# A mixture-of-experts layer on TensorE: gate and up of narrow visits with tokens stationary on column quarters, and weights in 2 KB packets

## The diff under test

The ring's pieces are now four blocks of 128 rows by 512 columns in place of eight by 256, so a row of a piece is 2 KB and not 1 KB, for all weights; where a product needs all 1024 rows it waits for two pieces. The first four pieces of an expert are released together, and the next four together. Dense products take 512 columns where they took 256. A visit of at most 96 tokens has a routine of its own: gate and up have 32 tokens stationary on each column quarter and 256 weight columns moving, in six rounds (3 groups of 32 tokens for each half of the columns); VectorE copies each round's sums to SBUF, PE transposes them back, and VectorE and ScalarE go on from there with 96 columns. All four pieces of the down-projection are released at its end.

```diff
-        ring = sb("ring", [P, RING, KD, PIECE])
+        ring = sb("ring", [P, RING, KQ, HALF])
...
         def columns(w, first):
-            return w[:, first:first + PIECE].rearrange("(k p) n -> p k n", p=P)
+            return [w[q * KQ * P:(q + 1) * KQ * P, first:first + HALF].rearrange("(k p) n -> p k n", p=P) for q in range(2)]
...
-                w, first = (w_gu, (i // 2) * PIECE + (i % 2) * D) if i < 8 else (w_down, (i - 8) * PIECE)
-                return w[bass.ds(e, 1), :, first:first + PIECE].rearrange("a (k p) n -> p (a k) n", p=P)
+                w, first = (w_gu, (i // 4) * HALF + (i // 2 % 2) * D) if i < 8 else (w_down, (i - 8) // 2 * HALF)
+                at = (i % 2) * KQ * P
+                return w[bass.ds(e, 1), at:at + KQ * P, first:first + HALF].rearrange("a (k p) n -> p (a k) n", p=P)
...
-                                    sp.wait_ge(S["pair_summed"], v * FT + 2 * (i // 2 + 1))
+                                    sp.wait_ge(S["pair_summed"], v * FT + 4 * (i // 4 + 1))
...
+                    both_ready = (v * 4 + 4, v * 4 + 4) if width <= 96 else (v * 4 + 3, v * 4 + 4)
+                    weigh_rows(0, [half(6), half(7)], both_ready, layout(width), early=True).then_inc(S["y_made"], 2)
...
+            def narrow_visit(v):
+                link.loop(v, LINKS_PER_VISIT)
+                e = dve.value_load(v_int[0:1, 0, bass.ds(v, 1)], min_val=0, max_val=NE - 1)
+                dve.wait_ge(S["y_made"], v * 4 + 4)
+                V.tensor_copy(here[:, :, :], look[:, :, :])
+                link(V.tensor_copy(bias_e[:, :], bgu[:, bass.ds(e, 1), :].rearrange("p a j -> p (a j)")))
+                write_list(v + 1)
+
+                def copy_raw(u):
+                    dve.wait_ge(S["raw_summed"], v * 6 + (u + 1))
+                    V.tensor_copy(raw_sb[:, u % 2, :], bank[u % 2][:, 0:PIECE]).then_inc(S["raw_copied"], 1)
+
+                def turned(j, up):
+                    parts = bank[2 + j % 2][:, 0:3 * P].rearrange("p (r q t) -> p q r t", r=3, q=4)
+                    return parts[:, 2 * up + j // 2 % 2, :, :]
+
+                def grouped(buf, j):
+                    return buf[:, j % 2, 0:96].rearrange("p (r t) -> p r t", r=3)
+
+                for u in range(4):
+                    copy_raw(u)
+                for j in range(FT):
+                    if j == 2:
+                        copy_raw(4)
+                    if j == 4:
+                        copy_raw(5)
+                        read_list(v + 1)
+                        take_rows(v)
+                    if j % 4 == 0:
+                        dve.wait_ge(S["raw_turned"], v * 6 + (3 * (j // 4) + 3))
+                    V.tensor_scalar(grouped(g_buf, j), turned(j, 0), bias_e[:, j:j + 1], LIMIT, ALU.add,
+                                    ALU.min).then_inc(S["g_made"], 1)
+                    V.tensor_scalar(grouped(u_buf, j), turned(j, 1), bias_e[:, FT + j:FT + j + 1], LIMIT + 1,
+                                    ALU.add, ALU.min).then_inc(S["pair_read"], 1)
+                    if j >= 1:
+                        finish_pair(v, j - 1, 96)
+                    dve.wait_ge(S["pair_read"], v * FT + (j + 5))
+                    V.scalar_tensor_tensor(out=t_buf[:, j % 2, 0:96], in0=u_buf[:, j % 2, 0:96], scalar=1.0 - LIMIT,
+                                           in1=g_buf[:, j % 2, 0:96], op0=ALU.max, op1=ALU.mult).then_inc(S["t_made"], 1)
+                finish_pair(v, FT - 1, 96)
+                y_out(v, 96)
...
-                    for i in range(4):
-                        w = piece(OUT + i)
-                        ins = product(wide[0][:, i * PIECE:(i + 1) * PIECE], ((mixT[k][:, t * P:(t + 1) * P], w[:, k, :]) for k in range(KD)))
+                    for i in range(2):
+                        w = both(OUT + 2 * i)
+                        ins = product(wide[0][:, i * HALF:(i + 1) * HALF], ((mixT[k][:, t * P:(t + 1) * P], w(k, 0, HALF)) for k in range(KD)))
...
-                    if j % 2 == 0:
-                        pe.wait_ge(piece_loaded[j], v * 16 + 16)
-                        pe.wait_ge(piece_loaded[j + 1], v * 16 + 16)
                     pe.wait_ge(S["pair_read"], v * FT + (j + 1))
                     if j < 2:
                         pe.wait_ge(S["y_made"], v * 4 + 2)
                     for half_p in range(2):
-                        w = ring[:, ring_slot(2 * (j // 2) + half_p)]
-                        ins = product(bank[j % 4][:, half_p * SLOTS:half_p * SLOTS + max(n, P)],
-                                      ((w[:, k, (j % 2) * P:(j % 2 + 1) * P], xT[:, k, 0:max(n, P)]) for k in range(KD)))
+                        for k in range(KD):
+                            i = 4 * (j // 4) + 2 * half_p + k // KQ
+                            if j % 4 == 0 and k % KQ == 0:
+                                pe.wait_ge(piece_loaded[i], v * 16 + 16)
+                            ins = M.matmul(bank[j % 4][:, half_p * SLOTS:half_p * SLOTS + max(n, P)],
+                                           ring[:, ring_slot(i), k % KQ, (j % 4) * P:(j % 4 + 1) * P], xT[:, k, 0:max(n, P)],
+                                           start=k == 0, stop=k == KD - 1)
...
+            def narrow_visit(v):
+
+                def raw_products(u):
+                    h, r = u // 3, u % 3
+                    pe.wait_ge(S["raw_copied"], v * 6 + (u + 1))
+                    for k in range(KD):
+                        for q in range(4):
+                            i = 4 * h + 2 * (q // 2) + k // KQ
+                            if r == 0 and k % KQ == 0 and q % 2 == 0:
+                                pe.wait_ge(piece_loaded[i], v * 16 + 16)
+                            ins = M.matmul(bank[u % 2][32 * q:32 * q + 32, 0:PIECE], xT[:, k, 32 * r:32 * r + 32],
+                                           ring[:, ring_slot(i), k % KQ, (q % 2) * PIECE:(q % 2 + 1) * PIECE],
+                                           start=k == 0, stop=k == KD - 1)
+                    ins.then_inc(S["raw_summed"], 1)
+
+                def turn_raw(u):
+                    h, r = u // 3, u % 3
+                    pe.wait_ge(S["raw_copied"], v * 6 + (u + 3))
+                    if r == 0:
+                        pe.wait_ge(S["pair_read"], v * FT + 4 * (h + 1))
+                    for c in range(2):
+                        ins = M.transpose(bank[2 + c][:, r * P:(r + 1) * P], raw_sb[:, u % 2, c * P:(c + 1) * P], ident[:, :])
+                        if r == 1 and c == 0:
+                            ins.then_inc(S["pair_summed"], 4)
+                    ins.then_inc(S["raw_turned"], 1)
+
+                pe.wait_ge(S["x2_made"], v * 4 + 4)
+                for u in range(6):
+                    raw_products(u)
+                    if u >= 1:
+                        turn_raw(u - 1)
+                    if u == 3:
+                        pe.wait_ge(S["y_made"], v * 4 + 4)
+                        make_list(v + 1)
+                gathered(v + 1)
+                following = pe.value_load(v_int[0:1, 1, bass.ds(v + 1, 1)], min_val=0, max_val=CLASSES)
+                turn_next(v, 96, following, (0, 1))
+                turn_raw(5)
+                pe.wait_ge(S["gather_ready"], v + 2)
+                def down_part(step, ks):
+                    bank_q, col = step // 2, (step % 2) * PIECE
+                    for k in ks:
+                        if step != 1:
+                            pe.wait_ge(S["act_made"], v * FT + (k + 1))
+                        for quad in range(4):
+                            token, s = (quad, step) if quad < 3 else (step, 3)
+                            i = 8 + 2 * (s // 2) + k // KQ
+                            if k % KQ == 0:
+                                pe.wait_ge(piece_loaded[i], v * 16 + 16)
+                            ins = M.matmul(half(6 + bank_q)[32 * quad:32 * quad + 32, col:col + PIECE], actT[:, k, 32 * token:32 * token + 32],
+                                           ring[:, ring_slot(i), k % KQ, (s % 2) * PIECE:(s % 2 + 1) * PIECE],
+                                           start=k == 0, stop=k == FT - 1)
+                    return ins
+
+                down_part(0, range(0, KQ))
+                down_part(2, range(0, KQ))
+                turn_next(v, 96, following, (2, 3))
+                down_part(0, range(KQ, FT))
+                down_part(2, range(KQ, FT))
+                down_part(1, range(FT)).then_inc(S["y_summed"], 4)
```

More of the change, by code:

```diff
@@ L51 @@
 PIECE = 256
+KQ = 4
 SLOTS = 256
@@ L257, in decoder_layer @@
         n_vis = sb("n_vis", [P, 1], I32)
+        raw_sb = sb("raw_sb", [P, 2, PIECE])
         settled_v = sb("settled_v", [1, 1])
@@ L281, in decoder_layer @@
             list_made list_summed gather_ready gathered_a gathered_b x2_turned x2_made
-            pair_summed g_made pair_read t_made s_made act_made y_summed y_made
+            pair_summed raw_summed raw_copied raw_turned g_made pair_read t_made s_made act_made y_summed y_made
```

(69 more changed lines are left out.)

## What the kernel has to compute

```python
def expert_block(args):
    tok, e = args
    xb = h_ext[tok]
    gu = xb @ w_gu[e] + b_gu[e]
    gate = jnp.minimum(gu[:, :D_FF], SWIGLU_LIMIT)
    up = jnp.clip(gu[:, D_FF:], -SWIGLU_LIMIT, SWIGLU_LIMIT)
    act = (up + 1.0) * (gate * jax.nn.sigmoid(SWIGLU_ALPHA * gate))
    return act @ w_down[e] + b_down[e]
```

## Where the time went without the edit

| what | value |
| --- | --- |
| time, median of 3 (lowest to highest) | 2405.28 us (2404.74 to 2406.74) |
| the profiled execution's own time, and its span | 2403.8 us, 2402.1 us |
| PE busy (share of the span) | 2288.4 us (95%) |
| DVE busy, ACT busy | 1078.4 us (45%), 447.7 us (19%) |
| DMA rate, mean of the span | 210 GB/s |
| DMA rate, mean of 800 to 1100 us | 326 GB/s |
| PE busy in each 40 us from 800 to 1120 us | 40.00 us |
| granted PE clock from 760 to 2000 us | 1.00 |
| visits of at most 96 tokens (count of the L1120 form 96x512 from wide) | 9 |
| first start of L1120, the scaling of a visit's output | 792.9 us |

### Profiler output for the unedited kernel

The page is one execution under the profiler, slowest core; times in us unless marked ns, Lnnn a source line. Parts: engine busy times, 40 slices in busy tenths (PEclk is TensorE's granted clock), DMA queues, the critical chain, the costliest instruction groups (busy, mean ns, idle before and its releaser), DMA issues.

```text
span 2402.1 us, 44668 instructions
## 1 busy us (share of the span) xinstructions
PE 2288.4 (95%) x17208; PEld 1911.8 (80%) x17209; DVE 1078.4 (45%) x2772; ACT 447.7 (19%) x906; POOL 247.0 (10%) x336
## 2 busy tenths in 40 slices
PE   6999999998976999999999999999999999999994
PEld 3444466667855898988999999999999999999993
DVE  6499327662665454544434334333333233333222
ACT  3110013550111212121111211111111111111012
POOL 3000000001000111111111111011010000000002
PEclk9999997999987999999999999999999999999997
DMA  9732000002219999999999999887887777777734
GB/s 307 235 117 76 18 1 1 1 1 73 84 57 300 338 329 319 330 317 330 315 307 312 305 304 307 268 260 233 261 257 227 223 227 228 226 213 231 231 88 155
DMA packets 467187, 505.12 MB, mean 210 GB/s; under 512 B 19384, under 2 KB 452232, under 8 KB 467112
## 3 DMA queue, kind: packets, MB, share of 16 engines
q1 hardware_dynamic: 445792, 467.69, 60.6%
q0 software_dynamic: 19200, 35.32, 6.0%
q10 hardware_dynamic: 2120, 1.04, 0.2%
HBM read 491.38 MB, written 47.19 MB: 224 GB/s over the span
## 4 chain that ended last, share of the span: by engine, by line
PE 90%; DVE 3%; SPq 3%; DMA 2%; issue 1%; POOL 1%; ACTq 0%; POOLq 0%; ACT 0%; DVEq 0%
PE bank L1201 50%; PE wide L1520 17%; PE wide L1201 10%; PE bank L1520 4%; PE wide L1486 2%; PE wide L1338 2%; PE bank L1365 1%; SPq L377 1%; PE bank L1380 1%; SPq L356 1%; PE bank L1235 1%; DVE arena L878 1%; PE bank L1463 1%; DMA ring<-in_w_ada 0%; PE bank L1397 0%
## 5 line engine op out<-in xcount | busy, mean ns | idle before, releaser
L1201 PE MATMUL bank<-arena,ring 128*128 128x128 f32 (+6 forms) x8448 | 1174.8, 301 | 2.7 <-ACT arena L711 1.8
L1201 PEld LDWEIGHTS bank<-arena,ring 128*128 128x128 f32 x8448 | 1103.2, 191 | 68.5 <-issue 67.3
L1520 PE MATMUL wide<-ring,arena 128*32 128x256 f32 (+1 forms) x3200 | 419.8, 380 | 0.0
L1520 PEld LDWEIGHTS wide<-ring,arena 128*32 128x32 f32 (+1 forms) x3200 | 331.6, 147 | 73.4 <-issue 3.0
L1159 DVE TENSOR_SCALAR arena<-bank,bias_e 128x256 f32<-128x256 f32 x256 | 123.8, 484 | 538.1 <-PE bank L1201 537.8
L728 ACT ACTIVATE arena<-arena 128x256 f32<-128x256 f32 x256 | 106.6, 416 | 1240.0 <-DVE arena L1159 1240.0
L1120 DVE SCALAR_TENSOR_TENSOR arena<-wide,here,arena 128x512 f32<-128x512 f32 (+3 forms) x91 | 58.7, 645 | 363.0 <-PE wide L1520 362.6
L522 POOL TENSOR_TENSOR settled<-minus_half 1x1 f32<-1x1 f32 x99 | 18.4, 186 | 1387.5 <-DVE arena L1120 858.0
L818 DVE SCALAR_TENSOR_TENSOR arena<-arena,conv_cols 128x1024 f32<-128x1024 f32 x120 | 154.2, 1285 | 4.3
L711 ACT ACTIVATE arena<-wide,ada,scale 128x256 f32<-128x256 f32 x264 | 126.9, 560 | 128.2 <-PE wide L1486 128.2
L1161 DVE TENSOR_SCALAR arena<-bank,bias_e 128x256 f32<-128x256 f32 x256 | 121.8, 476 | 0.0
(11 more groups left out here) (275 smaller groups left out, 1451.0 us busy)
## 6 DMA issues: line engine op xcount, KB each, us to landing
ring<-in_w_gu SPq DMA_DIRECT2D x256, 1024.0 KB, 7.8
ring<-in_w_down SPq DMA_DIRECT2D x128, 1024.0 KB, 7.5
ring<-in_w_ada SPq DMA_DIRECT2D x24, 1024.0 KB, 11.1
ring<-in_w_in SPq DMA_DIRECT2D x10, 1024.0 KB, 8.2
arena<-in_x SPq DMA_DIRECT2D x16, 512.0 KB, 4.9
ring<-in_w_out SPq DMA_DIRECT2D x4, 1024.0 KB, 5.3
xn_rows<-arena SPq DMA_DIRECT2D x8, 512.0 KB, 2.6
sum_rows<-arena SPq DMA_DIRECT2D x8, 512.0 KB, 2.8
```

The costliest lines, as they stand in the source:

```text
L1201: ins = M.matmul(ps, w, m, start=i == 0, stop=i == len(pairs) - 1)
L1520: ins = M.matmul(ps[bank_q][at:at + m, col:col + PIECE], actT[:, k, token:token + m], w[:, k, :], start=k == 0, stop=k == FT - 1)
```

## Forecast, written ahead of the run

PE was taken to set the end of the nine narrow visits: 9 + 2.3 + 0.5 - 5.6 = +6.2 us each, +56 us in all. 2405 + 56 - 4 = 2457, taken as 2452 us; 2412 to 2474 eight times in ten.

## Timing with the edit

The edit cost 3.7% of the run time.

| | before | after |
| --- | --- | --- |
| time, median | 2405.01 us (2404.66 to 2406.74, 4 runs) | 2496.11 us (2494.84 to 2499.18, 4 runs) |
| ratio, 95% interval | | 1.0372 (1.036 to 1.0384) |
| profiled execution's own span | 2402.1 us | 2495.4 us |
| start of the first visit's gate and up | 751.54 us | 753.72 us |
| start of the first visit of the next class | 1124.41 us | 1217.09 us |

The kernel is 91.1 us slower. The two spans differ by 93.3 us: 2.2 us ahead of the visits, 90.5 us in the nine narrow visits, 0.6 us in all that follows. So it is 10.1 us for each narrow visit, and the rest of the kernel, which also has the 2 KB rows, moved by 2.8 us in all. In the kernel before the first narrow visit took 44.6 us, as it began at a granted clock of 0.71 and PE waited 1.8 us at its end; the seven behind it took 40.9 us each.

What follows compares the result with a forecast made beforehand.

Steps and rivals of the forecast that it cites:

- 4 us for the 2 KB rows: At the start and in the dense part, fewer, wider matmuls with 2 KB packets may give 4 us back.
- 5 us for gathers that land sooner: Gathers may land sooner where the weight queue has gaps, so 2452 us was taken instead of the summed 2457.
- gate and up on the column quarters, with the raw transposes: Narrow visits: 29.1 us of gate and up becomes 21.6 us of matmuls plus 1.9 us of transposes, saving 5.6 us each.
- PE waits for the gathered rows: Narrow visits: 2.1 us to issue, 6.7 to landing, 0.5 for the raw copy, 0.3 covered; PE stands still 9 us.
- the fourth raw transposes wait for VectorE: Narrow visits: banks are freed only after the fifth raw copy, four 96-column reads and two operations; about 2.3 us each.
- what comes behind the last raw transposes: Narrow visits: down matmuls nearly cover VectorE's four tiles; 0.5 us added per visit.

## Looking back

### Why the prediction was wrong

The direction was right and the place too: a loss in the narrow visits, through PE's wait for the gathered rows. The size was not: 2452 us forecast, with 2474 as the upper end, 2496.11 measured. Of these 44 us, 35 lie in the nine narrow visits (10.1 us each for 6.2), and 9 are two amounts that the forecast took off and that did not come: 4 us for the 2 KB rows and 5 us for gathers that land sooner. By visit, in us:

| step | forecast | measured |
| --- | --- | --- |
| gate and up on the column quarters, with the raw transposes | -5.6 | -5.3 |
| PE waits for the gathered rows | +9.0 | +11.7 |
| the fourth raw transposes wait for VectorE | +2.3 | +1.8 |
| what comes behind the last raw transposes | +0.5 | +2.2 |
| one visit | +6.2 | +10.4 as the sum, +10.1 by the visits' starts |

The last two differ because the steps are taken from the visits behind the first: in the kernel before, the first took 44.6 us and those behind it 40.9.

**The main cause.** VectorE read the list of the next visit only behind the copy of the last raw sums, and PE asked for the gathered rows at once: PE stood still for 104.9 us in nine visits. With the list read ahead of the copies of the last two raw sums, about 8.6 us sooner, and nothing else changed, PE stood still for 22.9 us and the kernel took 2408.76 us instead of 2496.11; with the list also made earlier by PE, so that the wait was gone from all visits but the first, it took 2385.74 us against 2406.2 us of the kernel before.

**The step that failed: the size of that wait.** The forecast took the way to the first gather's issue (2.1 us) and a landing of 6.7 us. But a visit issues two gathers, and PE waits for both. The second goes out 1.38 us after the first (884.64, 886.02) and lands 6.9 us later in the median of the nine visits, and PE starts 1.15 us behind that landing. From the list copy this is 2.1 + 1.4 + 6.9 + 1.15 = 11.6 us for the 8.8 of the forecast. By the measured wait it is 2.7 us a visit, 24 us in all: 1.4 us for the second issue, 1.15 us from landing to start, which the forecast put at nothing, and 0.2 us of longer landing. The trace of the kernel before had the whole way in the one narrow visit that waited, its first:

```profile
776.32 1.14 POOL L529 DMA_INDIRECT arena<-xn_rows,gather_i  x1 [0.30 <-issue]
...
784.28 0.65 PE L1486 MATMUL wide<-ident,arena 128*128 128x128 f32 x4 [1.78 <-issue]
```

From the second gather to PE's start are 8.0 us there, and with 2.1 us from the list copy to the first gather and 1.4 us to the second that makes 11.5 us. By the program the transposes of these visits read the rows of the first gather alone, which landed 0.8 us before the second (891.90, 892.72); no run left the second wait out.

**A second term, too small: the work behind the wait.** The forecast had 0.5 us for VectorE's tiles and held PE at full clock. PE's granted clock was 0.50 at the end of the idle stretch, and it took 2.2 us longer: 1.6 us in the 64 records (5.26 for 3.66 us), the rest in the transposes. With PE kept busy through the wait by 44 matmuls of no use, the clock stayed at 1.00 in seven of the nine visits and those records took 3.66 us, but PE then waited 1.0 us for ScalarE in the same place, and the kernel only fell to 2489.11 us, the nine visits by 3.2 us. So at full clock too some 1.3 us a visit stand where the forecast had 0.5, 1.0 of them the wait for ScalarE.

**Right: the saving.** From start to start, the first two rounds of raw products took 7.0 us, the other four 3.6 us each and their transposes 2.1 us in all: 23.5 us, as forecast. Gate and up before were two halves of 14.4 us, 28.8 us for the 29.1 of the forecast, so that 5.3 us were saved and not 5.6. 113 ns for a matmul on a quarter is what the down-projection had shown. The Trainium skill, "TensorE: Matmul & The Clock Gate", in the table of "Why this matters for your kernels", has small-M matmuls of different column groups run at once; the trace agrees, with records of 380 ns that follow each other every 57 ns.

**Right: the second wait.** The transposes of the fourth round need banks that VectorE empties behind a copy of the fifth raw sums: 1.78 us each time, 2.3 forecast.

**Wrong, but small: 4 us back from the 2 KB rows.** The weights did come faster: the last of the first set was there at 45.5 us for 47.9. But PE's products behind that last piece are now 512 columns wide, 7.0 us for 3.6, so that nothing was won at the start. In the trace of the changed kernel and those of its four variants the first visit began between 750.5 and 753.9 us, before at 751.5. With the new rows and the old routine for the narrow visits the kernel took 2410.59 us, 4.4 us over the kernel before, and 1.0 us a visit of that run is the later start of the output scaling, which is no matter of the rows.

What is open: the 1.8 us and the 1.0 us a visit that are left in the form without the gather wait were not taken away, so that they cost 9 x 2.8 us was not shown by a run; they are only read from its trace, where 5.3 - 2.8 = 2.5 us of gain a visit is near the 2.3 us measured (40.9 to 38.6). Why the gathers landed a little later than before is open too: from issue to landing the first of a visit took 0.4 us and the second 0.8 us longer in the changed kernel, 0.7 and 1.0 us longer with the new rows and the old routine, but at most 0.3 us longer with the list read sooner (medians of the nine visits).

### What to carry to other kernels

Where a routine is rewritten to be shorter on the engine that bounds it, look for what the old order had hidden behind that engine's work: here a chain of list, issue and landing of 11 us had 13 us of PE's work beside it (the list copied at 812.1, the rows asked for at 825.3), and in the new order none (the list copied at 882.55, PE done at 882.5). The chain's length is that of the last transfer that is waited for, from its own issue to the start of the engine that waits, and a visit that did wait shows it whole. A wait of this length on PE is paid a second time in the clock of what follows: 2.2 us a visit here by the rows, but only 0.9 us came back when the clock was kept up, as PE then met another wait.

### What the runs showed of the hardware

- PE's granted clock fell to 0.50, half of full speed, in an idle stretch of 11.4 us and was still low in the first 5 us of work behind it (0.53 in 893 to 899 us, 1.00 from 899 on). With the list read 8.6 us sooner the idle stretch was 2.5 us, and behind it the four transposes took 0.65 us, as at full clock, in seven of the nine visits; in the other two, behind 3.5 and 2.4 us, they took 1.11 and 0.95 us.
- With rows of 2 KB the weights moved at 393 GB/s in the 8 us of the gather wait, where the kernel before, with rows of 1 KB, had 326 GB/s over its narrow visits and at most 356 in any 8 us from 790 to 1120, at a DMA share of 1.01 to 1.05 for the 1.05 here; while the first weights were loaded, up to 50 us, the rates were 365 to 416 GB/s for 347 to 392.
- The two gathers of a visit moved 0.36 MB in 288 packets together, and each took 6.7 to 7.9 us from issue to landing in the narrow visits of the changed kernel. The Trainium skill, "DMA: Bandwidth & Descriptors", "Anatomy of one DMA", gives about 2.0 us plus the bytes at 436 GB/s for a transfer issued by GpSimd, an estimate of at most 2.8 us here, were all 0.36 MB in one of the two; the measured median of 7.3 us under the load of the weights decides, some 4.5 us more.
